# Two-layer hybrid model on one core: the last expert by column halves, another sequence of the last expert loads, another query layout in attention

**Profiler page.** One profiled execution on the slowest core, in us unless ns is written; L12 is line 12 of the kernel. 1 busy time (PEld: TensorE's weight loads), 2 busy tenths in 40 slices (PEclk: granted clock), 3 DMA queues, 4 the chain that ended last, 5 costly groups with the idle time before them and its releaser, 6 DMA issues.

```text
span 863.8 us, 11178 instructions
## 1 busy us (share of the span) xinstructions
PE 797.2 (92%) x4504; PEld 467.7 (54%) x4504; DVE 272.7 (32%) x789; ACT 180.1 (21%) x449; POOL 54.4 (6%) x47
## 2 busy tenths in 40 slices
PE   6999999999999999999479999999999999999762
PEld 5887568845644434444238768555753444344331
DVE  1565855634411111112113133442631111121104
ACT  2442241512111011101013124552210111011002
POOL 1020220101100000000004000000300000000001
PEclk9999999999899999999789999999899999999878
DMA  9955332277589999999999630217998999999991
GB/s 312 385 204 179 99 114 98 99 291 269 183 327 370 392 396 393 393 396 393 392 395 374 236 113 6 93 49 262 399 395 318 395 393 392 397 392 392 395 390 55
DMA packets 108994, 248.91 MB, mean 288 GB/s; under 512 B 4936, under 2 KB 7568, under 8 KB 108944
## 3 DMA queue, kind: packets, MB, share of 16 engines
q1 hardware_dynamic: 103808, 241.18, 75.1%
q0 software_dynamic: 1456, 5.26, 1.8%
q10 hardware_dynamic: 3680, 1.77, 0.8%
HBM read 247.13 MB, written 1.06 MB: 287 GB/s over the span
## 4 chain that ended last, share of the span: by engine, by line
PE 81%; DVE 6%; DMA 5%; SPq 3%; issue 1%; ACT 1%; POOL 0%; ACTq 0%; POOLq 0%; PEldq 0%; DVEq 0%
PE bank L916 18%; PE bank L588 16%; PE bank L944 10%; PE bank L895 6%; PE bank L954 5%; SPq L494 3%; PE bank L1182 3%; PE bank L838 3%; DMA arena<-in_moe_w_up 3%; DMA arena<-in_moe_w_down 2%; PE bank L561 2%; PE bank L910 2%; PE bank L1170 2%; PE bank L597 2%; PE bank L968 2%; PE bank L820 1%
## 5 line engine op out<-in xcount | busy, mean ns | idle before, releaser
L1235 ACT ACTIVATE arena<-bank 128x512 f32<-128x512 f32 (+6 forms) x154 | 71.8, 471 | 511.6 <-PE bank L916 145.9
L916 PE MATMUL bank<-arena 128*64 128x512 f32 x704 | 155.3, 593 | 0.0
L588 PE MATMUL bank<-xT,arena 128*128 128x256 f32 x640 | 144.3, 384 | 1.2 <-DVE xT L1590 1.0
L588 PEld LDWEIGHTS bank<-xT,arena 128*128 128x128 f32 x640 | 121.4, 192 | 19.5 <-issue 3.2
L916 PEld LDWEIGHTS bank<-arena 128*64 128x64 f32 x704 | 49.7, 137 | 95.6 <-issue 95.3
L944 PE MATMUL bank<-arena 128*64 128x512 f32 x352 | 80.0, 596 | 0.0
L968 PE MATMUL bank<-arena 128*32 128x256 f32 x512 | 38.8, 470 | 25.5 <-DMA arena<-in_moe_w_up 25.5
L1993 DVE COPY arena<-bank 64x512 f32<-64x512 f32 x24 | 16.7, 694 | 134.4 <-PE bank L944 134.4
L895 PEld LDWEIGHTS bank<-arena,xN 128*128 128x128 f32 x448 | 53.8, 194 | 6.8 <-issue 4.8
L895 PE MATMUL bank<-arena,xN 128*128 128x128 f32 x448 | 55.1, 278 | 1.4 <-ACT arena L1235 1.4
L2210 POOL TENSOR_TENSOR xN<-xN,arena 128x512 f32<-128x512 f32 x14 | 20.1, 1452 | 556.3 <-DVE xN L1800 556.3
(11 more groups left out here) (228 smaller groups left out, 756.9 us busy)
## 6 DMA issues: line engine op xcount, KB each, us to landing
arena<-in_moe_w_gate SPq DMA_DIRECT2D x32, 2048.0 KB, 18.6
arena<-in_moe_w_up SPq DMA_DIRECT2D x32, 2048.0 KB, 21.1
arena<-in_moe_w_down SPq DMA_DIRECT2D x30, 2048.0 KB, 19.3
arena<-in_a_w_in SPq DMA_DIRECT2D x7, 2048.0 KB, 20.7
arena<-in_b_w_kv SPq DMA_DIRECT2D x4, 2048.0 KB, 22.1
arena<-in_a_w_out SPq DMA_DIRECT2D x2, 2048.0 KB, 7.9
arena<-in_b_w_q SPq DMA_DIRECT2D x2, 2048.0 KB, 22.4
arena<-in_b_w_out SPq DMA_DIRECT2D x2, 2048.0 KB, 8.1
```

Source lines behind the costliest of these rows:

```text
L588: last = pe.matmul(ps(name, i)[:, 0:T], slot(n)[:, kc, ct * P:(ct + 1) * P], xT[:, kc, :], start=kc == 0, stop=kc == KC - 1)
L916: last = pe.matmul(GU[par][64 * half:64 * half + 64, :], xeT[:, kc, par * CAP:(par + 1) * CAP], w[:, :, kc, 256 * half:256 * half + 256], ...
L1235: return act.activation(out_, in_, f, **kw)
```

**Timings so far.**

- time, median of 3 runs: 865.83 us (863.96 to 868.47)
- the profiled execution: 865.8 us, span 863.8 us
- PE busy: 797.2 us (92%)
- DVE, ACT busy: 272.7 us (32%), 180.1 us (21%)
- HBM: 247.13 MB read, 287 GB/s over the span
- chain that ended last: PE 81%, DVE 6%, DMA 5%, SPq 3%
- stage of experts, layer 1, 640 to 800 us: PE busy 159.31 of 160 us, 383 GB/s
- 800 to 824 us: PE busy 17.93 us, granted clock 0.86, 394 GB/s
- 824 to 844 us: PE busy 10.80 us, granted clock 0.74, 361 GB/s
- 844 to 864 us: PE busy 5.34 us, DVE 8.62 us, 53 GB/s

**Reference program.**

```python
# x: (1, 256, 1024); DEPTH = 2; ALPHA = (2*DEPTH)**0.25
for l in range(2):
    if l == 0: h = gated_deltanet_mixer(x, ...)          # layer 0
    else:      h = diff_attention_mixer(x, ...)          # layer 1
    x = layer_norm(ALPHA * x + h, ...)
    y = grouped_moe(x, ...)
    x = layer_norm(ALPHA * x + y, ...)

# grouped_moe: 16 experts, every token goes to 2 of them
for e in range(16):
    h = silu(x @ w_gate[e]) * (x @ w_up[e])              # w: 1024 x 512
    y = y + gate[..., e:e + 1] * (h @ w_down[e])         # 512 x 1024

# diff_attention_mixer, per head and query block of 128 (2 maps a head, 8 heads)
s = einsum(q_blk, k) * scale + bias[rel distance]        # causal, -inf where rel < 0
p = softmax(s)
attn = p[:, :, 0] - lam_val * p[:, :, 1]
o = einsum(attn, v)
```

**Modification.** Last expert: its down matrix comes in two loads of 512 columns each; product, copies and scatter are done for the left half and then for the right. Each scatter product signals its own Y bank at once; the flag is read by TensorE afterwards, and ScalarE and VectorE wait for the end of an overflow pass themselves, if there is one. Loads: gate 15 and up 15 now stand ahead of down 13, and TensorE does the gate and up products of the last expert ahead of the down product of the second of the last four. Attention: the bias is loaded straight to its place with its rows reversed; the queries are written reversed within each block of 128, and the attention is turned with the reversal matrix in place of the identity. The residual products of the attention output move from steps 12 and 13 to behind the loop, where six warm-up products stood. The statistics of the layer norm go in the order (0,0), (1,0), (0,1), (1,1).

```diff
@@ loads (SyncE)
+                if part == "d" and e == NE - 1:
+                    dst = slot(key, FE // P)
+                    sp.dma_start(dst[:, :, 0:512], src[:, :, 0:512]).then_inc(ld_half, 16)
+                    sp.dma_start(dst[:, :, 512:1024], src[:, :, 512:1024]).then_inc(slot_loaded[home[key][0]], 16)
+                    return
...
-                    expert_load(layer, "g", e)
-                    expert_load(layer, "u", e)
+                    for part in sorted("gu", key=lambda part: freed.get(previous[layer, part, e], -1)):
+                        expert_load(layer, part, e)
...
-                for e in range(FIXED + 1, NE):
+                for e in range(FIXED + 1, NE - 2):
                     both(e)
                     expert_load(layer, "d", e - 1)
-                expert_load(layer, "d", NE - 1)
+                both(NE - 2)
+                both(NE - 1)
+                for e in range(NE - 3, NE):
+                    expert_load(layer, "d", e)
@@ TensorE
+                def down_last(half):
+                    e = NE - 1
+                    if half == 0:
+                        pe.wait_ge(s["ht_ready"], e + 1)
+                        pe.wait_ge(s["lite_left"], 2)
+                        pe.wait_ge(s["lite_right"], 2)
+                        pe.wait_ge(ld_half, 16 * (layer + 1))
+                    else:
+                        pe.wait_ge(s["lite_left"], 3)
+                        pe.wait_ge(s["lite_right"], 3)
+                        after_load(pe, (layer, "d", e))
+                    dn = slot((layer, "d", e), FE // P)
+                    for fc in range(4):
+                        for c in range(4):
+                            at_ = 512 * half + P * c
+                            last = pe.matmul((XG, YD)[half][32 * c:32 * c + 32, 0:P], hTG[:, 1, fc * LITE:(fc + 1) * LITE],
+                                             dn[:, fc, at_:at_ + P], start=fc == 0, stop=fc == 3)
+                    last.then_inc(s["down_done" if half else "last_half"], 1)
+
+                def scatter_last(half):
+                    pe.wait_ge(s["lite_left"], 4 + half)
+                    pe.wait_ge(s["lite_right"], 4 + half)
+                    for tt in range(TT):
+                        ins = pe.matmul(Y[2 * tt + half][:, :], hTG[:, 1, 256 + tt * P:256 + (tt + 1) * P],
+                                        ys[:, half * 512:(half + 1) * 512], start=False, stop=True, skip_group_check=True)
+                        filled(ins, f"y{layer}", 2 * tt + half)
...
                     turn_lite(1)
+                    pe.wait_ge(s["ht_ready"], NE - 2)
+                    gate_up_lite(3)
                     down_lite(1)
-                    gate_up_lite(3)
                     turn_lite(2)
                     down_lite(2)
                     turn_lite(3)
-                    down_lite(3)
+                    for half in range(2):
+                        down_last(half)
+                        scatter_last(half)
...
-                pe.wait_ge(s["ys_ready"], 2 * NE)
-                scatter(GROUPS - 1, ready=False)
-                pe.wait_ge(s["scattered"], GROUPS)
...
-                    pe.wait_ge(s["o_done"], NE * (PASSES - 1) + 1)
-                for i in range(4):
-                    pe.sem_inc(full[where[f"y{layer}", i][0]], 1)
...
-            pe.wait_ge(ld_bias, 16)
-            for i in range(4):
-                before_fill(pe, "bias", i)
-                filled(pe.matmul(ps("bias", i)[:, :], reverse, braw[:, 2 * i:2 * i + 2, :], start=True, stop=True), "bias", i)
...
-                    last = pe.transpose(ps("atT", i)[:, kt * P:(kt + 1) * P], at[:, i % 2, kt * P:(kt + 1) * P], ident)
+                    last = pe.transpose(ps("atT", i)[:, kt * P:(kt + 1) * P], at[:, i % 2, kt * P:(kt + 1) * P], reverse)
...
-                elif k == 12:
-                    pe.wait_ge(Sm["x_ready"], 8)
-                    residual("yb", (0, 1))
                 elif k == 13:
-                    residual("yb", (2, 3))
                     for i in range(2):
                         turn_heads(i)
...
-            before_fill(pe, "oTb", 2)
-            stay_warm(6, 4)
+            pe.wait_ge(Sm["x_ready"], 8)
+            for i in range(4):
+                tt, n = i // 2, i % 2
+                pe.matmul(ps("yb", i)[:, :], alphaI, xN[:, tt, n * 512:(n + 1) * 512], start=False, stop=False)
@@ ScalarE and VectorE
+                def result_last(half):
+                    act.wait_ge(s["down_done" if half else "last_half"], NE if half else 1)
+                    for c in range(2):
+                        at_ = 512 * half + P * c
+                        last = go(ys[3 * LITE:P, at_:at_ + P], (XG, YD)[half][32 * c:32 * c + 32, 0:P], ACT.Copy)
+                    last.then_inc(s["lite_left"], 1)
...
-                go(qz[0:DH, h, 0, :], ps(name, i)[0:DH, 0:T], ACT.Copy, scale=DH ** -0.5)
-                emptied(go(qz[DH:P, h, 1, :], ps(name, i)[DH:P, 0:T], ACT.Copy, scale=DH ** -0.5), name, i)
+                for half in range(2):
+                    a = half * DH
+                    last = go(qz[a:a + DH, h, half, :].rearrange("p (b c) -> p b c", c=P)[:, :, ::-1],
+                              ps(name, i)[a:a + DH, 0:T].rearrange("p (b c) -> p b c", c=P), ACT.Copy, scale=DH ** -0.5)
+                emptied(last, name, i)
...
-            for i in range(4):
-                wait_full(dve, "bias", i)
-                emptied(dve.tensor_copy(bias[:, 2 * i:2 * i + 2, :], ps("bias", i).rearrange("p (a b) -> p a b", a=2)), "bias", i)
-            wait_emptied(dve, "bias", 3)
+            dve.wait_ge(ld_bias, 16)
```

More of the change, by code:

```diff
@@ L190, in build @@
         bias = view(8192, HB, T)
-        braw = view(13312, HB, T)
         sc = view(10240, 2, 2 * T)
@@ L308, in build @@
         fill("v", 2, (6, 7))
-        fill("bias", 4, (4, 5, 6, 7))
         ITEMS = 2 * HB
@@ L370, in build @@
         ld_spare = sem("ld_spare")
+        ld_half = sem("ld_half")
         slot_loaded = [sem(f"slot{s}_loaded") for s in range(POOL)]
@@ L379, in build @@
         moe_sems = [{n: sem(f"moe{layer}_{n}") for n in """first_gate P_built G_built gathered xe_ready gu_done sg_ready h_ready ht_done
-            ht_ready down_done ys_ready scattered o_ranks o_P o_gathered o_xe o_loaded o_gu o_sg o_h o_ht o_htr o_down o_ys
+            ht_ready down_done ys_ready lite_left lite_right last_half scattered o_ranks o_P o_gathered o_xe o_loaded o_gu o_sg o_h o_ht o_htr o_down o_ys
             o_done""".split()} for layer in range(DEPTH)]
@@ L412, in settle_experts @@
                 used += [(layer, "g", 0), (layer, "u", 0)] if e == 0 else []
-                used += [(layer, "g", e + 1), (layer, "u", e + 1), (layer, "d", e)]
+                used += [(layer, "g", e + 1), (layer, "u", e + 1)] if e + 2 < NE else []
+                used += [(layer, "d", e)]
                 used += [(layer, "g", e + 2), (layer, "u", e + 2)] if e + 2 < NE else []
+                used += [(layer, "g", e + 3), (layer, "u", e + 3)] if e + 4 == NE else []
                 used += [(layer, "d", e + 1)] if e + 1 != SPARE else []
@@ L420, in settle_experts @@
                     settle((layer, part, e), s)
-                if e > FIXED:
+                if FIXED < e < NE - 2:
                     settle((layer, "d", e - 1), home[next(later)][0])
-            settle((layer, "d", NE - 1), home[next(later)][0])
+            for e in range(NE - 3, NE):
+                settle((layer, "d", e), home[next(later)][0])
             return used
@@ L427, in build @@
             settle(n, 3 + n % RING)
-        used = settle_experts(0, (home[4][0], home[5][0]), (home[6][0], home[7][0]), home[8][0], home[9][0])
-        left = sorted(range(3, POOL), key=lambda s: used.index(held[s]))
+        used = [settle_experts(0, (home[4][0], home[5][0]), (home[6][0], home[7][0]), home[8][0], home[9][0])]
+        left = sorted(range(3, POOL), key=lambda s: used[0].index(held[s]))
         for j in range(8):
@@ L432, in build @@
         at_b = [home[BASE_B + j][0] for j in range(8)]
-        settle_experts(1, (at_b[2], at_b[3]), (at_b[4], at_b[5]), at_b[6], at_b[7])
+        used.append(settle_experts(1, (at_b[2], at_b[3]), (at_b[4], at_b[5]), at_b[6], at_b[7]))
         def after_load(eng, key):
@@ L486, in _ @@
             which = {}
+            freed = {}
+            for layer in range(DEPTH):
+                freed.update({key: i for i, key in enumerate(used[layer])})
             def expert_load(layer, part, e):
@@ L946, in down, with scatter @@
                     last.then_inc(s["down_done"], 1)
-                def scatter(pair, ready=True):
-                    if ready:
-                        pe.wait_ge(s["ys_ready"], 4 * pair + 4)
+                def scatter(pair):
+                    pe.wait_ge(s["ys_ready"], 4 * pair + 4)
                     for i in range(4):
                         tt, c = i // 2, i % 2
```

(41 more changed lines are left out.)

**After the run.** The kernel now needs 1.6% less time.

| | before | changed |
|---|---|---|
| time, median | 866.62 us (863.96 to 868.47) | 852.12 us (849.87 to 853.29) |
| ratio | | 0.9835, 95% interval 0.9804 to 0.9865 |
| profiled execution, span | 865.8 us, 863.8 us | 849.87 us, 847.8 us |
| PE busy | 797.2 us (92%) | 789.7 us (93%) |
| HBM read, mean rate | 247.13 MB, 287 GB/s | 247.13 MB, 293 GB/s |

The kernel became faster by 14.3 us by the ratio (1.65% of 866.62), less than 2% but with an interval clear of 1; forecast were 9.9 us. The time of 852.12 us lies within the stated range, near its lower end.

What follows compares the result with a forecast made beforehand. TensorE's order of work, or the wait for the last weights, was taken to set the end of each changed stretch. 3.6 + 2.3 + 3.9 + 1.0 - 0.9 = 9.9 us, taking 865.8 to 856.0 us, range 851.0 to 861.5.

Steps and rivals of the forecast that it cites:

- The reordered expert loads: Expert weight loads, both layers: same bytes through an already full queue, so its end stays; no gain counted.
- whether the queue could run dry: Strongest counter-case: a moved last-expert load waits for its slot, 5.3 us per layer; about 870 us; chance of slower 0.03.
- The halves of the last expert with the direct bank signals: Ends of both layers: last down matrix 2.7 us earlier by halves; gain 3.6 us in layer 1, 2.3 in layer 0.
- The bias products: Attention: four bias products (3.43 us) with their gap go, 508.03 becomes 504.15; gain 3.9 us.
- Residuals out of steps 12 and 13: Attention steps 12 and 13: 1.72 us of residuals leave, then VectorE's chain limits; about 1.0 us gained.
- The loss behind the loop: Behind the attention loop: four residuals take about 3.4 us in place of 2.59 of warm-up; 0.9 us lost.
- The overflow flag's read on VectorE: Layer 1's end: VectorE reads the flag after its last copy, roughly 1 us no longer hidden behind the scatter.

**Why the prediction was right in direction and short in size.**

The main cause of the 14.3 us is the sequence in which the expert weights are loaded. With both changes to it undone, and all else of the change in place, the kernel took 0.9955 of the time before; with them it took 0.9835. They are worth 10.4 of the 14.3 us (the two ratios' difference times 866.62), give or take 4, as each ratio is known to 0.3 or 0.4%. The larger of the two is that gate and up of one expert are issued in the order in which their slots come free: put into the kernel before alone it gave 5.0 us (ratio 0.9942, 0.9910 to 0.9974), taken out of the changed kernel alone it cost 8.6 us (0.9934 left, 0.9909 to 0.9958). The other is the place of gate 15 and up 15 ahead of down 13. Undone alone it cost 5.0 us by the ratios, undone beside the first another 1.8 us; neither figure is clear of the noise, and its share isn't settled.

Step by step:

- **"The reordered expert loads move the same bytes through a queue that is already full; its end stays." This step failed.** The bytes are the same, but the queue was not full. In layer 1 it moved 238 GB/s from 655 to 665 us where the stretches beside it moved 385 and 397, which is 3.9 us of transfer lost, and in layer 0 it lost 4.6 us, because a load whose slot was busy stood ahead of one whose slot was free. With the issue sorted this hole is gone (387 GB/s). The page's row of GB/s before the change shows a dip there (318 in one slice), while TensorE was busy all through. The prediction did ask whether the queue could run dry, but only as a harm that the change might do, and held against it that slots are freed several matrices ahead; in the kernel before, gate 5's load stood at the head of the queue until its slot came free at 658.46 us. As both layers end by waiting for loads, part of the loss comes due 170 us later. Also, where up 15 lands was taken for a detail: before, TensorE stood idle for 7.26 us until it could start on up 15 at 833.52, the last gate and up product took 6.1 us at a mean granted clock of 0.59, and two down products followed. Counted from layer 1's first expert product that start lies at 205.3 us in the kernel before, and at 197.9 in the changed one.
- **The halves of the last expert with the direct bank signals, forecast at 3.6 us in layer 1 and 2.3 in layer 0: mis-sized, and for the wrong reason.** The term was priced as if an earlier last matrix let TensorE start 2.7 us earlier. In layer 1 the product was also held by a copy that ended 0.25 us before the load released it; in layer 0 it waited for the copy alone. In layer 1 the way from the start of the last down product to the fourth statistic fell from 9.96 to 8.50 us, 1.5 us. With the halves undone and the direct signals kept, the way from the scatter to the fourth statistic was 2.7 us shorter than before, so that gain belongs to the signals and the new order of the statistics. In layer 0 the way from that product to the transposes went from 13.80 to 14.45 us, as the first half scatter took 3.36 us at the lower clock; with the place of gate 15 and up 15 undone and this scatter at the higher clock it was 12.81 us. In the old sequence of loads the halves, the direct signals and the attention part together gave 3.9 us (0.6 to 7.2) where these terms summed to 9.9. In the new one, where the last load does hold the undivided product up, taking the halves out cost 2.7 us by the ratios, within the noise, and 1.8 and 1.9 us in the two traced stages.
- **The bias products, forecast at 3.9 us: right in mechanism, 3.4 in size.** The scores now follow the value product directly, and the four products' 3.4 us are gone. The 3.9 us counted up to 508.03 us and so took in the first score product of 0.44 us, which stays. The stage of attention and routing as a whole, with all its edits, is 1.6 to 3.3 us shorter over the traces of the five kernels that have it so.
- **Residuals out of steps 12 and 13, forecast at 1.0 us gained: wrong in sign.** The steps took 0.75 us more. Without these products the granted clock fell (0.81 from 549 to 558 us, against 1.00 before), and what TensorE still had on the path ran slower. With the residuals put back the steps are short again at a clock of 1.00. The loss behind the loop, forecast at 0.9, was 0.6.
- **The overflow flag's read on VectorE, forecast at 1 us on the path:** 0.29 us (the idle time ahead of the statistics at 834.98).

That the time came out within the range of 851.0 to 861.5 us is luck: most of the gain is owed to a cause that the sum did not contain. Its own terms, in a kernel that has them without the new sequence of loads, gave 3.9 us of the 14.3, which from 866.62 us would have been 862.7 us, outside the range.

The Trainium skill ("TensorE: Matmul & The Clock Gate", section "What's actually happening") says of the clock that "the default state is throttled, and activity releases the throttle". The traces agree in steps 12 and 13, where taking products away lowered the clock. The wait just ahead of a product does not tell its clock by itself: the same 32 records took 3.55 us behind a wait of 2.87 us for their load, 3.32 us behind one of 1.96 us, and 1.93 us behind one of 2.21 us.

**What to carry to other kernels.**

A stage that ends in a wait for loads can pay for a hole in its load stream 170 us earlier, at a place where TensorE is busy all through: look at the GB/s of every stretch of the stage, and where it dips, at what the issuing queue waits for. Not all of a hole need come due: of 3.9 us lost in layer 1, 1.7 reached the product that waits for the last load. If loads go through one queue, order them by the time at which their destinations come free, not by the order in which they are used. Before pricing an earlier last load, check which load the consumer waited for last, and when its other inputs were ready; a wait is put down to the one that came last, even if by a quarter of a microsecond. And work that looks like pure cost may be what holds TensorE's clock.

**What the runs showed of the hardware.**

- A load of 2 MB split into two of 1 MB with rows of 2 KB moved no slower: from 810 to 826 us, up to shortly before the last of them landed, the changed kernel read 400 GB/s, and the kernel before 394 from 800 to 824 us.
- ScalarE writes the queries reversed within each block at no cost: the six records of the first heads take 2.35 us in both kernels. Before, and then changed:

```profile
472.12 2.35 ACT L1235 ACTIVATE arena<-bank 64x256 f32<-64x256 f32 x6 [11.19 <-POOL arena L2261]
```

```profile
464.99 2.35 ACT L1272 ACTIVATE arena<-bank 64x256 f32<-64x256 f32 x6 [11.19 <-POOL arena L2318]
```

- A lower clock can eat a wait that was won: with sorted issue alone put into the kernel before, the last down product of layer 1 started 1.7 us earlier and took 3.32 in place of 1.93 us.
